# The decay and bias rows of heads 9 to 20 loaded from ScalarE's queue, behind the exponential of the preceding head

## The chip, the cores and the metric

One Trainium2 chip, all 8 cores. Each core computes 128 of the 1,024 output rows and runs the same program on its own slice of the inputs. The metric is the device time in microseconds of the slowest core; 407.47 us is the median of three runs of the kernel before.

## What is computed

One layer of a streaming encoder with 24 heads of width 64 in three groups of eight, on an input of 1,024 rows by 1,024 columns:

```
h = rmsnorm(x, norm_g);  proj = h @ w_in          # q, k, v, gate of three groups, 8 forget logits
stick-breaking: w = sigmoid(z) * prod(1 - sigmoid(z) of the later keys),   z = q k / 8
chunked:        p = softmax(q k / 8 + bias[clipped relative position]),    own chunk and 8 before
forgetting:     p = softmax(q k / 8 + cum[t] - cum[s]),  cum = cumsum(log_sigmoid(f + b_forget))
x + concat(o_group * silu(gate_group)) @ w_out
```

q and k of the last two groups pass an RMS norm per head. All matrix products are float32, split into a high and a low part and summed over three products.

## The kernel before, in words

The 24 heads run in six units of four heads: two stick-breaking units (heads 0 to 7), two forgetting units (heads 8 to 15), two band units of the chunked group (heads 16 to 23). `UNIT` holds that order. While the heads of one unit go through scores, softmax and values, TensorE projects the keys and values of the next unit, block by block of 128 rows. TensorE is given 1,002 matrix products of line 1310 alone, so the heads' small steps are strung between long stretches of projection.

The order of everything is a table of times, `AT`, from which `plan()` makes one list of steps, `PLAN`. Every engine and SP's queue walks through that same list and emits its own part of each step, in program order. Semaphores say when an operation may go; nothing is reordered at run time.

A forgetting or band head n goes like this:

- **rows to be added**: 128 rows of decay (1,024 columns, 512 KB, one row of DRAM scratch broadcast to 128 partitions) or of band bias (640 columns, 320 KB) are loaded into the one buffer `rb`. SP does it in its step `bias` (lines 698 to 712). It waits on `s_z` of head n - 1, since that head's rows lie in the same buffer until they have been added.
- for a forgetting head GpSimd masks the last block of `rb` (line 808), in its own program order.
- **scores** on TensorE (line 1400), then on VectorE the sum of scores and rows with its maximum (line 1167) and the sign change of the maximum (line 1171), which posts `s_z`.
- **exponential** on ScalarE (line 999), which waits on `s_z`.
- transposes (`pturn`, line 1409), their copies (1009, 1194), values (1422), gate and mix.

GpSimd also takes the power for the norm of each key block (`kmr`, line 775, for queries 797) and scales the keys (`rawkv`, line 779); TensorE then transposes those keys (line 1370). In GpSimd's order these stand behind the mask of line 808.

The weights come in chunks of 256 KB through a ring of seven buffers, `wraw` (`NRAW = 7`). SP loads a chunk (line 665) as soon as the low part of the chunk seven before it has been split off by VectorE (line 1069) or GpSimd (line 752). The loads stand in SP's program among the `bias` steps, so whatever parks SP at a `bias` step parks the weight loads behind it. ScalarE copies a chunk's high part (line 875) before VectorE takes its low part.

```
sp.wait_ge(*((s_z, SOFT[n - 1] + 1) if n - 1 in SOFT else (s_w, WEIGH[n - 1] + 1)))
...
nc.scalar.activation(zs(n), zs(n), ACT.Exp, bias=small[:, n % 4, 0:1],
```

Of the kernel before, what the change touches and what calls it, by code (L numbers as in the profile page):

```python
# [21 lines left out]
ACT = mybir.ActivationFunctionType  # L22
# [3 lines left out]
P = 128  # L26
SEQ = 1024
# [13 lines left out]
KT = DM // P  # L41
# [4 lines left out]
STICK, BAND, FOX = 0, 1, 2  # L46
# [4 lines left out]
HU = 4  # L51
# [3 lines left out]
LAST = HEADS - HU  # L55
# [16 lines left out]
def grp(u):  # L72
    return UNIT[u][0]
# [44 lines left out]
      "woe": 0.907, "woek": 0.254}  # L118

def plan():
    timed = []

    def at(t, *step):
        timed.append((t, len(timed), step))

    def when(name, u):

# [128 lines left out]
    for t, s in loads[NRAW:]:  # L257
        at(t, "load", *s[1:])
    timed.sort()
    return [s for _, _, s in timed]  # L260

PLAN = plan()

def order(*kinds):

    return {s: i for i, s in enumerate(s for s in PLAN if s[0] in kinds)}

# [45 lines left out]
assert [s[1] for s in PLAN if s[0] == "rs"] == list(range(NB // 2))  # L315
assert [s[2:] for s in CHUNKS if s[1] == "wo"] == [s[1:] for s in PLAN if s[0] == "wolo"] == WO
assert [s[1:] for s in PLAN if s[0] == "wo"] == WO
assert list(VEV) == sorted(VEV)
assert all([s for s in PLAN if s[0] == kind] == sorted(s for s in PLAN if s[0] == kind)
           for kind in ("scores", "pturn", "recip", "weigh", "bias", "gather", "qev", "qturn", "qg", "kvev"))  # L320
# [53 lines left out]
def build(nc, xT, xn, own, w_kvf, w_kv, w_qg, w_o, xfirst, consts, band_bias, out):  # L374
    decay_d = nc.dram_tensor("decay_scratch", (HG, SEQ), F32).ap()

    with ExitStack() as ctx:
# [198 lines left out]
        def added(n):  # L576

            return late_bias[:, n - LAST - 1, :] if n > LAST else rb[:, 0:width(n)]

        def bias_there(n):  # L580

            return (s_late[n - LAST - 1], 16) if n > LAST else (s_bias, 16 * (SOFT[n] + 1))

        def split_v(n):

            b0 = first_block(n)
            return late_v[:, n - LAST, :, :] if n >= LAST else vst[:, n % 2, b0:NB, :]
# [67 lines left out]
        @block.sync  # L655
        def _(sp):
            def load_chunk(c):
                if c >= len(CHUNKS):
                    return
                _, what, u, k = CHUNKS[c]  # L660
                src = {"kv": lambda: w_kvf[k] if u == FU else w_kv[u - (u > FU), k], "qg": lambda: w_qg[u, k],
                       "wo": lambda: w_o[u, k]}[what]()
                if c >= NRAW:
                    sp.wait_ge(*split_done(c - NRAW))
                sp.dma_start(chunk_raw(c), src).then_inc(s_raw[c % NRAW], 16)

            def load_x(i):
                if i >= len(XORD):
                    return
                _, k, h = list(XORD)[i]  # L670
                if i >= XS:
                    sp.wait_ge(s_xlo, i - XS + 1)
                c0 = 2 * P if i == 0 else 0
                sp.dma_start(xraw[i % XS][:, c0:HALF], xT[k, :, h * HALF + c0:(h + 1) * HALF]).then_inc(s_x[i % XS], 16)

            sp.dma_start(x0[:, :], xfirst).then_inc(s_xa, 16)
            sp.dma_start(wraw[:, 0, UW:2 * UW], w_kv[0, 0, :, UW:2 * UW]).then_inc(s_wa[1], 16)
            for i in range(XS):
                load_x(i)
                if i:  # L680
                    load_chunk(i)
            for step in PLAN:
                kind = step[0]
                if kind == "x":
                    load_x(XORD[step] + XS)
                    if XORD[step] + XS < NRAW:
                        load_chunk(XORD[step] + XS)
                if kind == "load":
                    load_chunk(CHUNK[("chunk",) + step[1:]])
                if kind == "rowload":  # L690
                    b = step[1]
                    if b >= 2:
                        sp.wait_ge(s_sq, b - 1)
                    sp.dma_start(rowbuf[b % 2], xn[b]).then_inc(s_row[b % 2], 16)
                if kind == "decay":
                    sp.wait_ge(s_evac, TURN["fturn",] + 1)
                    sp.dma_start(decay_d.rearrange("h (b t) -> (h b) t", t=P), decs).then_inc(s_fd, 16)
                if kind == "bias":
                    n = step[1]
                    if n == HU * FOX0:  # L700
                        sp.wait_ge(s_fd, 16)
                    elif n > LAST:
                        sp.wait_ge(s_vlo, LAST)
                        sp.wait_ge(*weights_turned(LAST - 1))
                    else:
                        sp.wait_ge(*((s_z, SOFT[n - 1] + 1) if n - 1 in SOFT else (s_w, WEIGH[n - 1] + 1)))
                    u, i = divmod(n, HU)
                    hd = HU * UNIT[u][1] + i
                    if grp(u) == FOX:
                        sp.dma_start(rb[:, 0:SEQ], decay_d[hd:hd + 1, :].broadcast_to([P, SEQ])).then_inc(s_bias, 16)  # L710
                    else:
                        sp.dma_start(added(n), band_bias[hd]).then_inc(bias_there(n)[0], 16)
                if kind == "resid":
                    sp.wait_ge(s_z, SOFT[LAST] + 1)
                    sp.dma_start(ores, own).then_inc(s_res, 16)
                if kind == "out":
                    c = step[1]
                    sp.wait_ge(s_sum, c + 1)
                    sp.dma_start(out[:, c * HALF:(c + 1) * HALF], ores[:, c * HALF:(c + 1) * HALF]).then_inc(s_out, 16)
            sp.wait_ge(s_out, 32)  # L720

        @block.gpsimd
        def _(pool):
# [18 lines left out]
            pool.wait_ge(s_xhi, 4)  # L742
            nc.gpsimd.dma_start(cst[:, :], consts).then_inc(s_gain, 16)
            pool.wait_ge(s_const, 3)
            for step in PLAN:
                kind = step[0]
                if kind == "wolo" and pool_splits(("chunk", "wo") + step[1:]):

# [80 lines left out]
        def _(act):  # L829
# [5 lines left out]
            for i in range(2):  # L835
                act.wait_ge(s_wa[i], 16)
                nc.scalar.activation(wkv[:, 0, 0, i * UW:(i + 1) * UW], wraw[:, 0, i * UW:(i + 1) * UW], ACT.Copy).then_inc(s_wah, 1)
            for step in PLAN:
                kind = step[0]
                if kind == "x":  # L840
                    _, k, h = step
# [152 lines left out]
                if kind == "soft" and step[1] in SOFT:  # L994
                    n = step[1]
                    act.wait_ge(s_z, SOFT[n] + 1)
                    if SOFT[n] >= 4:
                        act.wait_ge(s_rd, SOFT[n] - 3)
                    nc.scalar.activation(zs(n), zs(n), ACT.Exp, bias=small[:, n % 4, 0:1],  # L999
                                         accum_out=small[:, n % 4, 1:2]).then_inc(s_exp, 1)  # L1000
                if kind == "pturn":
                    _, n, h = step
                    m = TURN[step]
                    if n > LAST:
                        act.wait_ge(s_scores, LAST + 3 if n == LAST + 3 else LAST)
                    elif n:
                        act.wait_ge(s_pv, PVAL["values", n - 1, h] + 1)
                    act.wait_ge(s_turn, m + 1)
                    nc.scalar.activation(turned_part(n, h, 0), from_turn(n, h, m), ACT.Copy).then_inc(s_hi, 1)  # L1009
# [29 lines left out]
        def _(dve):  # L1039
# [7 lines left out]
            for i in range(2):  # L1047
# [1 line left out]
                dve.wait_ge(s_wah, i + 1)  # L1049
                nc.vector.tensor_tensor(wkv[:, 0, 1, cols], wraw[:, 0, cols], wkv[:, 0, 0, cols].bitcast(F32),  # L1050
                                        ALU.subtract).then_inc(s_wal, 1)
            for step in PLAN:
                kind = step[0]
                if kind == "x":
                    _, k, h = step
# [450 lines left out]
```

## Time and profile before

| | |
|---|---|
| runs | 407.42, 407.47, 408.68 us; median 407.47 |
| the profiled execution | 407.96 us |
| its longest span from first to last instruction | 405.7 us (core 6) |
| spans of the other cores | 403.1, 404.9, 388.3, 390.4, 389.1, 390.5 (cores 0 to 5), 404.9 (core 7) |
| busy, core 6: TensorE, ScalarE, VectorE, GpSimd | 388.9, 260.1, 248.2, 121.8 us |
| chain that ended last: TensorE | 84% of the span |
| same chain: DMA `rb<-decay_scratch` | 1.5% |

Cores 0, 1, 6 and 7 had a mean granted TensorE clock of 0.918 to 0.924 and cores 2 to 5 of 0.995, so the four slower cores decide the time. On core 6 the granted clock is below 0.9 only in the first 172 us; from there to the last slices it is 0.99 or 1.00. The steps that the change touches lie behind 205 us.

A row of a timeline gives start and duration in us, then engine and line, and in brackets how long the engine had been idle and who ended that. "SPq" and "ACTq" are the queues of SP and ScalarE, on which DMAs are issued.

### The profile page before, as it was taken

What the parts mean: (1) busy time and instruction counts of PE and PEld (TensorE: products, weight loads), DVE (VectorE), ACT (ScalarE), POOL (GpSimd) and SP (SyncE); (2) the same over time, 40 slices, a digit from 0 to 9 for tenths busy, and PEclk for the clock granted to TensorE, in tenths of its full rate; (3) what the DMA queues carried; (4) which work ended last, traced back from release to release, by engine and by line L of the source; (5) the groups of instructions that cost most, each with busy time, mean ns of one, the idle gap of its engine ahead of it and who ended that gap; (6) DMA issues with size and microseconds to landing.
All of it is one profiled execution on the core that took longest, in us unless ns stands there. A gap on an engine that the chain in (4) does not pass through costs nothing.

```text
span 405.7 us, 6165 instructions; the slowest of 8 cores (388.3 to 405.7 us)
## 1 busy us (share of the span) xinstructions
PE 388.9 (96%) x2102; PEld 333.9 (82%) x2102; DVE 248.2 (61%) x485; ACT 260.1 (64%) x518; POOL 121.8 (30%) x154
## 2 busy tenths in 40 slices
PE   8999999999999999999999989999999979889795
PEld 5788888999999988888888868887887769879683
DVE  3545329445365755575795655587657877675674
ACT  5656588745544857567697545577666796785660
POOL 1011120022033034323462222433323257453063
PEclk9888888888888888899999999999999999999989
DMA  7999657200011510061061335136355672516451
GB/s 202 291 311 278 184 163 183 79 26 27 26 32 28 125 53 2 3 182 55 26 179 48 98 65 193 42 89 198 78 165 173 167 186 87 159 33 164 151 147 53
DMA packets 23902, 48.19 MB, mean 119 GB/s; under 512 B 2672, under 2 KB 3264, under 8 KB 23872
## 3 DMA queue, kind: packets, MB, share of 16 engines
q1 hardware_dynamic: 23696, 47.66, 41.8%
q8 instruction: 17, 0.28, 0.3%
q10 hardware_dynamic: 144, 0.13, 0.1%
q14 instruction: 13, 0.11, 0.1%
q0 software_dynamic: 32, 0.01, 0.1%
HBM read 47.23 MB, written 0.56 MB: 118 GB/s over the span
## 4 chain that ended last, share of the span: by engine, by line
PE 84%; DVE 7%; ACT 4%; issue 2%; DMA 2%; POOL 0%; ACTq 0%; DVEq 0%; POOLq 0%
PE ps L1310 46%; PE ps L1357 8%; PE ps L1328 6%; PE ps L1400 5%; PE ps L1422 4%; PE ps L1409 4%; PE ps L1443 4%; PE ps L1370 2%; PE ps L1342 2%; DVE wkv L1069 2%; DMA rb<-decay_scratch 2%; DVE z L1167 1%; PE ps L1252 1%; DVE kst L1116 1%; DVE kst L1114 1%
## 5 line engine op out<-in xcount | busy, mean ns | idle before, releaser
L1310 PE MATMUL ps<-wkv,xs 128*128 128x512 f32 (+2 forms) x1002 | 236.8, 380 | 0.0
L1310 PEld LDWEIGHTS ps<-wkv,xs 128*128 128x128 f32 x1002 | 177.3, 202 | 26.6 <-DVE wkv L1069 0.4
L1069 DVE TENSOR_TENSOR wqg<-wraw,wqg 128x512 fp32r<-128x512 f32 x48 | 34.6, 720 | 23.8 <-ACT wqg L875 23.3
L1357 PE MATMUL ps<-wqg,xs 128*128 128x512 f32 x144 | 44.2, 417 | 2.7 <-DVE wqg L1069 2.7
L775 POOL TENSOR_TENSOR kmr<-kms,mhalf 128x4 f32<-128x4 f32 x26 | 28.7, 1103 | 56.3 <-DVE kms L1084 56.1
L1194 DVE TENSOR_TENSOR pt<-ps,pt 128x512 fp32r<-128x512 f32 (+1 forms) x42 | 26.7, 641 | 28.9 <-ACT pt L1009 28.3
L1009 ACT ACTIVATE pt<-ps 128x512 fp32r<-128x512 f32 (+1 forms) x42 | 23.3, 560 | 29.5 <-PE ps L1409 29.1
L813 POOL TENSOR_TENSOR z<-z,rb 128x1024 f32<-128x1024 f32 x8 | 18.2, 2272 | 77.0 <-DVE rb L1188 77.0
L875 ACT ACTIVATE wqg<-wraw 128x512 fp32r<-128x512 f32 x52 | 32.6, 628 | 9.0 <-DMA wraw<-w_qg 7.6
L1069 DVE TENSOR_TENSOR wkv<-wraw,wkv 128x512 fp32r<-128x512 f32 (+1 forms) x51 | 35.1, 710 | 3.6 <-ACT wkv L875 3.1
L1116 DVE SCALAR_TENSOR_TENSOR kst<-ps,cst,kst 64x256 fp32r<-64x256 f32 x52 | 25.1, 483 | 16.8 <-ACT kst L958 15.8
L1357 PEld LDWEIGHTS ps<-wqg,xs 128*128 128x128 f32 x144 | 27.4, 201 | 9.5 <-DVE wqg L1069 3.7
L875 ACT ACTIVATE wkv<-wraw 128x512 fp32r<-128x512 f32 (+1 forms) x55 | 33.0, 629 | 1.8 <-DMA wraw<-w_kv 1.5
L958 ACT ACTIVATE kst<-ps,cst 64x256 fp32r<-64x256 f32 x52 | 24.3, 467 | 14.9 <-PE ps L1370 14.5
L1328 PE MATMUL ps<-wkv,xs 128*128 128x256 f32 x192 | 31.1, 310 | 0.0
L999 ACT ACTIVATE z<-z,small 128x1024 f32<-128x1024 f32 (+1 forms) x12 | 12.5, 1045 | 26.3 <-DVE small L1171 26.3
L1328 PEld LDWEIGHTS ps<-wkv,xs 128*128 128x128 f32 x192 | 28.5, 221 | 0.6
L1114 DVE TENSOR_TENSOR kst<-ps,kst 64x256 fp32r<-64x256 f32 x32 | 13.5, 422 | 22.1 <-ACT kst L956 21.5
L1400 PE MATMUL ps<-kst,qst 128*128 128x512 f32 (+1 forms) x96 | 25.6, 390 | 1.0 <-DVE kst L1116 1.0
L1422 PE MATMUL ps<-pt,vst 128*128 128x256 f32 x148 | 25.5, 293 | 0.0
L1422 PEld LDWEIGHTS ps<-pt,vst 128*128 128x128 f32 x148 | 22.5, 197 | 2.1
L1409 PE MATMUL ps<-ident,z 128*128 128x128 f32 x148 | 23.5, 282 | 0.0
(141 smaller groups left out, 531.6 us busy)
## 6 DMA issues: line engine op xcount, KB each, us to landing
wraw<-w_qg SPq DMA_DIRECT2D x48, 256.0 KB, 4.8
wraw<-w_kv SPq DMA_DIRECT2D x39, 256.0 KB, 4.7
wraw<-w_o SPq DMA_DIRECT2D x24, 256.0 KB, 4.6
rb<-decay_scratch SPq DMA_DIRECT2D x8, 512.0 KB, 6.2
rawkv<-xT SPq DMA_DIRECT2D x15, 256.0 KB, 6.9
wraw<-w_kvf SPq DMA_DIRECT2D x8, 260.0 KB, 7.0
z<-xn SPq DMA_DIRECT2D x4, 512.0 KB, 6.2
rb<-xn SPq DMA_DIRECT2D x4, 512.0 KB, 8.4
```

Source lines behind the costliest of these rows:

```text
L775: nc.gpsimd.tensor_tensor(kmr[:, i % 4, :], kms[:, :], mhalf[:, 0:HU], ALU.pow).then_inc(s_kmr, 1)
L875: nc.scalar.activation(hi, shaped(chunk_raw(c), hi), ACT.Copy).then_inc(s_whi, 1)
L958: ins = nc.scalar.activation(dst, src, ACT.Copy, scale=gain_of(u, 1)[rows, :])
L1069: nc.vector.tensor_tensor(lo, shaped(chunk_raw(c), lo), hi.bitcast(F32), ALU.subtract).then_inc(s_wlo, 1)
L1116: ins = nc.vector.scalar_tensor_tensor(out=dst, in0=src, scalar=gain_of(u, 1)[rows, :], in1=hi, op0=ALU.mult, op1=ALU.subtract)
L1194: nc.vector.tensor_tensor(turned_part(n, h, 1), from_turn(n, h, m), turned_part(n, h, 0).bitcast(F32), ALU.subtract).then_inc(s_evac, 1)
L1310: ins = nc.tensor.matmul(ps[:, at, 0:w0], xk, wkv[:, k, w, 0:w0], **flags)
L1328: ins = nc.tensor.matmul(ps[:, 0, 0:UW], xs[:, x, k, b * P:(b + 1) * P], wkv[:, k, w, UW + HG:KVW], start=(k == 0 and q == 0), stop=(k == ...
L1357: ins = nc.tensor.matmul(psQ, xs[:, x, k, OWN * P:SEQ], wqg[:, k % 2, w, :], start=(k == 0 and q == 0), stop=(k == KT - 1 and q == 2))
L1400: ins = nc.tensor.matmul(psS[:, (h + 1) * HALF - wh:(h + 1) * HALF], qst[:, part, i, :], kst[:, place, at:at + wh], start=(part == 0), sto ...
L1409: ins = nc.tensor.transpose(psT(m)[:, j * P:(j + 1) * P], zs(n)[:, at:at + P], ident[:, :])
L1422: ins = nc.tensor.matmul(psO[:, i * UW:(i + 1) * UW].rearrange("p (v q) -> p v q", q=P), split_v(n)[:, b - bl[0], :], w, start=(b == bl[0] ...
```

## The change

SP no longer loads the rows of heads 9 to 20. ScalarE issues each of those twelve loads right behind the exponential of the head before, with no wait of its own; the exponential's wait on `s_z` is what stands ahead of it. SP keeps head 8 (with a wait on `s_w` of head 7 added) and heads 21 to 23, which have buffers of their own.

```diff
-            for step in PLAN:
+            for step in queue("SP"):
...
                     if n == HU * FOX0:
                         sp.wait_ge(s_fd, 16)
+                        sp.wait_ge(s_w, WEIGH[n - 1] + 1)
+                        sp.dma_start(added(n), bias_source(n)).then_inc(s_bias, 16)
                     elif n > LAST:
                         sp.wait_ge(s_vlo, LAST)
                         sp.wait_ge(*weights_turned(LAST - 1))
-                    else:
-                        sp.wait_ge(*((s_z, SOFT[n - 1] + 1) if n - 1 in SOFT else (s_w, WEIGH[n - 1] + 1)))
-                    u, i = divmod(n, HU)
-                    hd = HU * UNIT[u][1] + i
-                    if grp(u) == FOX:
-                        sp.dma_start(rb[:, 0:SEQ], decay_d[hd:hd + 1, :].broadcast_to([P, SEQ])).then_inc(s_bias, 16)
-                    else:
-                        sp.dma_start(added(n), band_bias[hd]).then_inc(bias_there(n)[0], 16)
+                        sp.dma_start(added(n), bias_source(n)).then_inc(bias_there(n)[0], 16)
...
                     nc.scalar.activation(zs(n), zs(n), ACT.Exp, bias=small[:, n % 4, 0:1],
                                          accum_out=small[:, n % 4, 1:2]).then_inc(s_exp, 1)
+                    if n < LAST:
+
+                        nc.scalar.dma_start(added(n + 1), bias_source(n + 1)).then_inc(s_bias, 16)
```

`bias_source(n)` is the source expression that stood in SP's branch. The diff also brings tables `NUDGE`, `SHIFT` and `GROUP` and a function `queue(engine)` that could shift steps of one engine; every entry of `SHIFT` is 0.0 and `NUDGE` is empty, so each engine still walks through `PLAN` as it was. The programs of TensorE, VectorE and GpSimd are the same instruction for instruction.

SP's queue before, from the last weight loads ahead of head 8 (L665 a weight chunk, L710 the rows of a head: 8 and 9, then 10, then 11):

```order
L665 DMA wraw<-w_qg 128x512 x3
L710 DMA rb<-decay_scratch 128x1024 x2
L665 DMA wraw<-w_qg 128x512 x2
L710 DMA rb<-decay_scratch 128x1024
L665 DMA wraw<-w_qg 128x512 x2
L710 DMA rb<-decay_scratch 128x1024
L665 DMA wraw<-w_qg 128x512
L665 DMA wraw<-w_kv 128x512 x2
```

SP's queue now, at the same place (lines 702 and 740 of the changed file are these loads):

```order
L702 DMA wraw<-w_qg 128x512 x3
L740 DMA rb<-decay_scratch 128x1024
L702 DMA wraw<-w_qg 128x512 x5
L702 DMA wraw<-w_kv 128x512 x2
L702 DMA wraw<-w_qg 128x512
L702 DMA wraw<-w_kv 128x512 x3
```

Only head 8's rows are left among the weight loads; the chunks that stood behind the rows of heads 9, 10 and 11 now follow each other.

ScalarE's program before, around the exponential of head 14 (L999), with the weight chunk of line 875 ahead of it and behind it:

```order
L1009 ACTIVATE pt<-ps 128x4x128 x2
L875 ACTIVATE wqg<-wraw 128x512
L999 ACTIVATE z,small<-z,small 128x1024
L875 ACTIVATE wqg<-wraw 128x512
L958 ACTIVATE kst<-ps,cst 64x2x128 x2
L875 ACTIVATE wqg<-wraw 128x512
```

ScalarE's program now, at the same place:

```order
L1044 ACTIVATE pt<-ps 128x4x128 x2
L907 ACTIVATE wqg<-wraw 128x512
L1031 ACTIVATE z,small<-z,small 128x1024
L1035 DMA rb<-decay_scratch 128x1024
L907 ACTIVATE wqg<-wraw 128x512
L990 ACTIVATE kst<-ps,cst 64x2x128 x2
```

The load of head 15's rows stands between the exponential of head 14 and the next weight chunk. The other eleven stand in the same way behind the exponentials of heads 8 to 13 and 15 to 19.

## Rows read from the trace of the kernel before

**Rows 1.** Cores: span and mean granted TensorE clock.
```profile
core 0: 403.1 us, clock 0.919
core 1: 404.9 us, clock 0.918
core 6: 405.7 us, clock 0.921
```

**Rows 2.** Chain that ended last, core 6, 290 to 345 us: start, duration, what.
```profile
295.58 6.28 DMA rb<-decay_scratch
...
308.19 0.53 ACT wqg L875
```

**Rows 3.** Timeline of SP's queue, core 6, 190 to 310 us.
```profile
230.16 0.33 SPq L710 DMA_DIRECT2D rb<-decay_scratch  x1
230.53 0.91 SPq L665 DMA_DIRECT2D wraw<-w_qg  x2
...
273.90 0.43 SPq L710 DMA_DIRECT2D rb<-decay_scratch  x1
...
306.95 0.33 SPq L710 DMA_DIRECT2D rb<-decay_scratch  x1
```

**Rows 4.** Timeline of GpSimd, core 6, 205 to 320 us.
```profile
237.66 0.29 POOL L808 TENSOR_SCALAR_AFFINE_SELECT rb<-rb 128x128 f32<-128x128 f32 x1 [9.57 <-DMA rb<-decay_scratch]
...
239.00 0.61 POOL L779 TENSOR_TENSOR rawkv<-rawkv,kmr 128x256 f32<-128x256 f32 x1
...
302.00 0.29 POOL L808 TENSOR_SCALAR_AFFINE_SELECT rb<-rb 128x128 f32<-128x128 f32 x1 [7.48 <-DMA rb<-decay_scratch]
...
312.14 0.29 POOL L808 TENSOR_SCALAR_AFFINE_SELECT rb<-rb 128x128 f32<-128x128 f32 x1 [5.95 <-DMA rb<-decay_scratch]
```

**Rows 5.** Timeline of TensorE, core 6, 215 to 340 us.
```profile
239.76 0.41 PE L1370 MATMUL ps<-ident,rawkv 128*128 128x128 f32 x2 [1.42 <-DVE pt L1194]
...
305.74 0.93 PE L1357 MATMUL ps<-wqg,xs 128*128 128x512 f32 x3 [0.34 <-DVE wqg L1069]
...
309.50 0.95 PE L1357 MATMUL ps<-wqg,xs 128*128 128x512 f32 x3 [0.16 <-DVE wqg L1069]
...
333.85 0.96 PE L1400 MATMUL ps<-kst,qst 128*128 128x128 f32 x4 [0.98 <-DVE kst L1116]
```

**Rows 6.** Timeline of VectorE, core 6, 207 to 292 us.
```profile
208.44 0.68 DVE L1069 TENSOR_TENSOR wkv<-wraw,wkv 128x512 fp32r<-128x512 f32 x1
...
227.69 0.95 DVE L1069 TENSOR_TENSOR wqg<-wraw,wqg 128x512 fp32r<-128x512 f32 x1
...
290.51 0.68 DVE L1069 TENSOR_TENSOR wqg<-wraw,wqg 128x512 fp32r<-128x512 f32 x1
```

**Rows 7.** Core 0: SP's queue, GpSimd and TensorE, one row of each timeline.
```profile
230.36 0.33 SPq L710 DMA_DIRECT2D rb<-decay_scratch  x1
235.47 0.45 POOL L808 TENSOR_SCALAR_AFFINE_SELECT rb<-rb 128x128 f32<-128x128 f32 x1 [7.91 <-DMA rb<-decay_scratch]
331.09 0.95 PE L1400 MATMUL ps<-kst,qst 128*128 128x128 f32 x4 [0.99 <-DVE kst L1116]
```

**Rows 8.** Core 1: the same, with its key transpose behind head 10's mask.
```profile
230.99 0.33 SPq L710 DMA_DIRECT2D rb<-decay_scratch  x1
239.36 0.41 PE L1370 MATMUL ps<-ident,rawkv 128*128 128x128 f32 x2 [0.20 <-POOL rawkv L779]
333.26 0.95 PE L1400 MATMUL ps<-kst,qst 128*128 128x128 f32 x4 [0.98 <-DVE kst L1116]
```

**Rows 9.** Timeline of ScalarE, core 6: the exponential of head 14.
```profile
306.95 1.15 ACT L999 ACTIVATE z<-z,small 128x1024 f32<-128x1024 f32 x1 [4.01 <-DVE small L1171]
```

**Rows 10.** Line 830: the one DMA of the kernel that ScalarE issues.
```profile
L830 ACTq DMA_DIRECT2D wraw<-w_kv x1: 402/402/402, 0.8 to 0.8; - x1
```

**Rows 11.** DMA issues of the page: count, KB each, median us to landing.
```profile
wraw<-w_qg SPq DMA_DIRECT2D x48, 256.0 KB, 4.8
```

**Rows 12.** Busy time by stretch, core 6 (us, then busy of PE, PEld, DVE, ACT, POOL).
```profile
257.00:285.00 28.00, 28.00 (x140) 22.86 (x139) 20.92 (x39) 20.91 (x43) 9.40 (x15) 1.00 0.37 104
```

More of the change, by code:

```diff
@@ L118 @@
       "woe": 0.907, "woek": 0.254}
+NUDGE = {}
+SHIFT = {"SP load": 0.0, "SP bias": 0.0, "SP rowload": 0.0,
+         "POOL wolo": 0.0, "POOL norm": 0.0, "POOL bias": 0.0, "POOL weigh": 0.0, "POOL gather": 0.0, "POOL mixhi": 0.0,
+         "ACT rows": 0.0, "ACT chunk": 0.0, "ACT norm": 0.0, "ACT vev": 0.0, "ACT turn": 0.0, "ACT soft": 0.0,
+         "ACT vsplit": 0.0, "ACT gather": 0.0, "ACT mixhi": 0.0,
+         "DVE chunk": 0.0, "DVE norm": 0.0, "DVE turn": 0.0, "DVE soft": 0.0, "DVE recip": 0.0, "DVE weigh": 0.0,
+         "DVE vsplit": 0.0, "DVE gfin": 0.0, "DVE gather": 0.0, "DVE mixhi": 0.0}
+GROUP = {"kturn": "turn", "qturn": "turn", "fturn": "turn", "pturn": "turn", "gturn": "turn",
+         "kvev": "norm", "knorm": "norm", "qev": "norm", "kscale": "norm", "qscale": "norm"}
 def plan():
@@ L124, in at @@
     def at(t, *step):
-        timed.append((t, len(timed), step))
+        timed.append((t + NUDGE.get(step, 0.0), len(timed), step))
     def when(name, u):
@@ L259, in plan, with queue, place @@
     timed.sort()
-    return [s for _, _, s in timed]
-PLAN = plan()
+    return [(t, s) for t, _, s in timed]
+TIMED = plan()
+PLAN = [s for _, s in TIMED]
+def queue(engine):
+    def place(i):
+        t, s = TIMED[i]
+        kind = "chunk" if s[0] == "wolo" and engine == "DVE" else s[0]
+        return t + SHIFT.get(f"{engine} {GROUP.get(kind, kind)}", 0.0), i
+    return [PLAN[i] for i in sorted(range(len(PLAN)), key=place)]
 def order(*kinds):
@@ L317 @@
 assert [s[1:] for s in PLAN if s[0] == "wo"] == WO
+PROJ = order("proj")
+assert [s for s in PROJ if s[1] or s[2] >= FIRST] == sorted(s for s in PROJ if s[1] or s[2] >= FIRST)
+assert all(PROJ["proj", 0, b, k] < PROJ["proj", 0, b, k + 1] for b in range(FIRST) for k in range(KT - 1))
+assert all(PROJ["proj", 0, b // 4 * 4, k] <= PROJ["proj", 0, b, k] for b in range(FIRST) for k in range(KT))
+assert PROJ["proj", 0, 2, 0] < PROJ["proj", 0, 3, 0]
+assert list(order("projv")) == sorted(order("projv"))
 assert list(VEV) == sorted(VEV)
@@ L582, in bias_there, with bias_source @@
             return (s_late[n - LAST - 1], 16) if n > LAST else (s_bias, 16 * (SOFT[n] + 1))
+        def bias_source(n):
+            u, i = divmod(n, HU)
+            hd = HU * UNIT[u][1] + i
+            return decay_d[hd:hd + 1, :].broadcast_to([P, SEQ]) if grp(u) == FOX else band_bias[hd]
         def split_v(n):
@@ L744, in _ @@
             pool.wait_ge(s_const, 3)
-            for step in PLAN:
+            for step in queue("POOL"):
                 kind = step[0]
@@ L837, in _ @@
                 nc.scalar.activation(wkv[:, 0, 0, i * UW:(i + 1) * UW], wraw[:, 0, i * UW:(i + 1) * UW], ACT.Copy).then_inc(s_wah, 1)
-            for step in PLAN:
+            for step in queue("ACT"):
                 kind = step[0]
@@ L1051, in _ @@
                                         ALU.subtract).then_inc(s_wal, 1)
-            for step in PLAN:
+            for step in queue("DVE"):
                 kind = step[0]
```

## The prediction

> **What bounds the kernel now.** I read the cores first [rows 1], since the time is that of the slowest core. Cores 6, 1 and 0 end at 405.7, 404.9 and 403.1 us at the same granted clock (0.918 to 0.921), so the 2.6 us between core 6 and core 0 are not clock: core 0 runs the same program with fewer stalls, and it is my yardstick below. The chain that ended last is 84% TensorE; the one long piece in it that the change touches is the load of head 14's rows, 6.28 us from 295.58 us on [rows 2]. TensorE's timeline then says what such a load costs: small waits, each a release that came late [rows 5].
>
> Two heads matter. **Head 10**: SP issues its rows at 230.16 us [rows 3], GpSimd's mask starts at 237.66, so they took 7.50 us. GpSimd had idled 9.57 us for them, and behind the mask, in program order, stand the power and the scaling of a key block, which ends at 239.00 + 0.61 = 239.61 us [rows 4]. TensorE's transpose of that block starts at 239.76 after 1.42 us of idling [rows 5]. The page blames VectorE's `pt`, but the transpose needs only the copy before that one; on core 1 the same wait, 0.20 us there, is put down to GpSimd's `rawkv` [rows 8]. **Head 14**: issued at 295.58, mask at 302.00, 6.42 us [rows 2, 4]. The power for the queries' norm stands behind that mask, VectorE stands behind the power, and the chain goes on through head 14's sum, its exponential and the weight chunk copied right behind it (308.19) to TensorE at 309.50 [rows 2, 5]. TensorE's waits there are 0.34 and 0.16 us.
>
> **What the change removes.** The issue of the twelve loads moves from SP to ScalarE; SP no longer parks at `s_z`. The two weight loads that went right behind head 10's rows, at 230.53 [rows 3], were held by that alone. The first of them reuses a buffer whose low part was split by 208.44 + 0.68 = 209.12 us [rows 6], 21 us earlier. Now SP issues a chunk when its buffer is free. The last split before head 10's issue ends at 227.69 + 0.95 = 228.64, so one load starts 1.5 us ahead of those rows, instead of two right behind them. For head 14 the last split before ends at 290.51 + 0.68 = 291.19 [rows 6]; a chunk takes 4.8 us to land [rows 11], so at 295.58 it has all but landed, where several loads used to follow at once.
>
> What does that give? The nearest rows for a load with no weight load right behind it are head 15's: issued at 306.95, mask at 312.14, 5.19 us [rows 3, 4]. On core 0 head 10's rows took 235.47 - 230.36 = 5.11 us even with the two loads behind [rows 7]. Upper bound: no better than today, 7.50 and 6.42. I take 5.2 to 5.7, since head 15 is the same transfer on the same core. Head 10's key block is then ready some 2 us earlier, more than the 1.42 us wait, and head 14's about 1.2 us earlier, more than 0.34 + 0.16. By TensorE's waits core 6 gains 1.42 + 0.34 + 0.16 = 1.92 us.
>
> A second account goes by the yardstick. From the issue of head 10's rows to the scores of head 16 core 6 needs 333.85 - 230.16 = 103.69 us, core 1 333.26 - 230.99 = 102.27, core 0 331.09 - 230.36 = 100.73 [rows 3, 5, 7, 8]. With core 0's interval core 6 would gain 2.96 us and core 1 1.54.
>
> **What it adds.** Twelve issues on ScalarE. The only one the kernel has there took 402 ns [rows 10]; SP's take 0.33 or 0.43 us [rows 3]. Bounds: nothing, if the issue runs while the exponential computes (1.15 us for a forgetting head [rows 9], less for a band head with its 640 columns in place of 1,024), or about 0.4 us each between the exponential and ScalarE's next operation. Before head 14's exponential ScalarE is idle for 4.01 us and starts at once when `s_z` comes [rows 9]; so the issue, standing right behind, comes within a tenth of a microsecond of the moment at which SP issues today. I take nothing, as the row shows an engine with empty hands that only waits for `s_z`, and the 0.40 us of the issue fit into 1.15. The other eleven stand alike, and none of the exponentials is followed by work that must start before it ends.
>
 No run here shows it yet; by it the issue costs nothing, and its opposite is the third rival.
>
> **What moves for nothing.** Head 12's rows go much earlier, since SP reached that step only at 273.90 [rows 3], behind weight loads whose buffers were not free; head 16's too. Between 257 and 285 us TensorE is busy 28.00 of 28.00 us [rows 12], so head 12's early rows meet no wait. The weight chunks that now come early meet no wait either: where TensorE waits for a chunk in this stretch, it is for VectorE's split of it [rows 5], which waits for ScalarE's turn and not for a transfer. GpSimd's other waits for a mask shrink too, but they are idle time of an engine that is not the bound. Head 8's added wait is met long before. Heads 21 to 23 stay.
>
> **Sum**, against the profiled execution (407.96 us, 2.26 over its span of 405.7; 0.49 over the median of the runs). By waits: core 6 405.7 - 1.92 = 403.8, core 1 404.9 less 0.20 at head 10 and about 0.5 at head 14 = 404.2, which is then the slowest, a gain of 1.5 us. By core 0's interval: core 6 402.7, core 1 403.4, core 0 403.1, a gain of 2.3 us. The middle is 1.9: 406.06 for the profiled execution, 405.6 us on the scale of the median. A measurement of this kernel can tell about 0.3%, 1.2 us, from no change: faster means below 406.2, slower above 408.7.
>
> **Rivals.**
>
> 1. *The loads land no sooner (no change, 407.4 us).* All 128 copies read one 4 KB row of DRAM, and core 0's 5.11 us with the same two loads behind [rows 7] speak for another cause than the weight loads, such as a neighbour core's traffic. Against it: head 15's 5.19 us on core 6 [rows 3, 4]. If it is so, the 7.50 and 6.42 us stay and the gain is 0 to 0.5 us: 407.0 to 407.5. The Trainium skill ("DMA: Bandwidth & Descriptors", Issuing engines are not separate DMA queues) speaks for this rival: issuing from several engines saves only the sequencer's time, as all run on the same 16 DMA engines.
>
> 2. *Part of the gain is lost to the next wait (406.3 to 407 us).* TensorE waits again for VectorE's splits behind head 15 and for head 16's keys (0.98 at 333.85 [rows 5]). If those come from VectorE's own backlog and not from TensorE, only half of the 1.9 arrives, 1.0 us. Against: core 0 has the same 0.99 [rows 7] after an interval 2.96 us shorter.
>
> 3. *The issue waits for the exponential and holds ScalarE (slower).* Place: heads 14, 15 and 18, where the chain runs through the exponential and the operation behind it. If the issue starts only when the exponential has ended, the rows go 1.15 us later, head 10's key block and head 14's power come as late as today (5.2 + 1.2 = 6.4 us), and each of the three operations behind an exponential on the chain starts 0.40 us later, 1.2 us in all: 407.5 + 1.2 = 408.7. With landings as long as today's it is 1.15 more at head 10 and 14 each, 411 us. It decides as soon as an issue stands more than 0.3 us behind its exponential's start. For it: nothing in this trace shows an issue behind an activation.
>
> 4. *The change doesn't do what it says:* if SP were held by full buffers anyway, no weight load would move. Against: the buffer free at 209.12 and the load at 230.53.
>
> **Chances.** Forecast 0.60, rival 1 0.16, rival 2 0.10, rival 3 0.12, rival 4 0.02. The predicted time is the forecast's, 405.6. Its own range is 404.3 (a little beyond core 0's interval everywhere) to 406.2. To hold 8 in 10 I reach over rivals 1 and 2: 404.2 to 407.8. Faster: 0.60 and a third of rival 2, 0.63. Same: rivals 1, 4, the rest of 2 and a part of 3, 0.27. Slower: 0.10.
>
> **What would show it.** Right: the twelve issues at the start of their exponentials; weight loads between 209 and 229 us in place of 230.53; masks of heads 10 and 14 at 5.2 to 5.7 us behind the issue on core 6; TensorE's wait before line 1370 near 239 gone, and its waits at 305.7 and 309.5 too; the four slow cores within 1 us of each other. Wrong: an issue more than 1 us behind its exponential's start, a mask still 6.4 to 7.5 us behind the issue, or gaps of 0.3 us and more between an exponential's end and ScalarE's next operation.

## The result: 0.5% faster

The median fell by 2.4 us, from 408.29 us (15 runs) to 405.86 us (13 runs). A few executions run with a group of cores at a clock that has no match on the other side (some of those near 0.81 take 24 us more, one with none at 0.92 takes 14 less); the ratio is of runs that can be compared, and the tables of the experiments leave such executions out. That ratio is 0.9951, 95% interval 0.9930 to 0.9973, so about 2.0 us are gained, where 1.9 had been forecast. The profiled execution took 404.77 us; its slowest cores are 3 and 2.

Cores of the change: span and mean granted TensorE clock.

```profile
core 2: 401.5 us, clock 0.924
core 3: 402.7 us, clock 0.920
```

Since the granted clock moves a core's span by far more than this change does, spans are compared below among cores at a clock between 0.905 and 0.935 alone ("0.92 cores"). The kernel before has a mean of 404.59 us for them beside the first set of experiments and of 404.61 beside the second (36 core spans each, on two chips); the change has 402.78 (92 core spans, all its runs). So the gain at equal clock is 1.8 us.

**The issue.** ScalarE's timeline, core 3, heads 13 and 14 (start, duration, then idle time before and what ended it):

```profile
294.26 1.15 ACT L1031 ACTIVATE z<-z,small 128x1024 f32<-128x1024 f32 x1 [2.83 <-DVE small L1206]
294.27 0.33 ACTq L1035 DMA_DIRECT2D rb<-decay_scratch  x1
...
304.22 1.16 ACT L1031 ACTIVATE z<-z,small 128x1024 f32<-128x1024 f32 x1 [2.61 <-DVE small L1206]
304.23 0.33 ACTq L1035 DMA_DIRECT2D rb<-decay_scratch  x1
...
305.38 0.62 ACT L907 ACTIVATE wqg<-wraw 128x512 fp32r<-128x512 f32 x1
```

The issue starts 0.01 us after its exponential, lasts 0.33 us, and the next weight chunk starts 1.16 us after the exponential's start, as if nothing stood between. All twelve issues on all eight cores start 0.01 us behind theirs.
**The weight loads.** SP's timeline, core 3, around head 10:

```profile
218.19 6.74 SPq L702 DMA_DIRECT2D wraw<-w_kv  x2
228.67 0.33 SPq L702 DMA_DIRECT2D wraw<-w_qg  x1
235.88 12.56 SPq L702 DMA_DIRECT2D wraw<-w_kv  x3
```

The loads come one by one as buffers fall free; the pair right behind head 10's rows [rows 3] is gone, and the last load ahead of them starts 1.8 us before they are issued (at 230.45 us).

**The rows.** GpSimd's timeline, core 3, the masks of heads 10, 14 and 15:

```profile
235.92 0.29 POOL L840 TENSOR_SCALAR_AFFINE_SELECT rb<-rb 128x128 f32<-128x128 f32 x1 [8.51 <-DMA rb<-decay_scratch]
...
299.27 0.29 POOL L840 TENSOR_SCALAR_AFFINE_SELECT rb<-rb 128x128 f32<-128x128 f32 x1 [6.08 <-DMA rb<-decay_scratch]
...
309.84 0.77 POOL L840 TENSOR_SCALAR_AFFINE_SELECT rb<-rb 128x128 f32<-128x128 f32 x1 [6.38 <-DMA rb<-decay_scratch]
```

Head 10's rows were issued at 230.45: 5.47 us to the mask, where core 6 needed 7.50 before [rows 3, 4]. Head 14's: 299.27 - 294.27 = 5.00, where it was 6.42. One core is not enough here, as the cores differ: over the eight cores head 10's rows now take 4.28 to 6.52 us (mean 5.21; before 5.12 to 7.49, mean 6.35) and head 14's 3.46 to 5.00 (mean 4.22; before 4.70 to 6.59, mean 5.94). The page's table of DMA issues has 4.9 us as the median of the seven from ScalarE:

```profile
wraw<-w_qg SPq DMA_DIRECT2D x48, 256.0 KB, 4.5
...
rb<-decay_scratch ACTq DMA_DIRECT2D x7, 512.0 KB, 4.9
```

**TensorE's waits.** TensorE's timeline, core 3. Between 205 and 345 us four waits above 0.15 us are left (the view lists no shorter ones), these three and one of 0.75 us at 343.29:

```profile
320.00 0.98 PE L1392 MATMUL ps<-wqg,xs 128*128 128x512 f32 x3 [0.17 <-DVE wqg L1104]
...
323.66 0.98 PE L1392 MATMUL ps<-wqg,xs 128*128 128x512 f32 x3 [1.63 <-DVE wqg L1104]
...
330.96 0.96 PE L1435 MATMUL ps<-kst,qst 128*128 128x128 f32 x4 [0.99 <-DVE kst L1151]
```

The 1.42, 0.34 and 0.16 us of [rows 5] are gone, and the first of the three was longer before, on core 6:

```profile
322.88 0.96 PE L1357 MATMUL ps<-wqg,xs 128*128 128x512 f32 x3 [0.55 <-DVE wqg L1069]
```

Busy time by stretch on core 3, heads 9 to 10 and heads 13 to 14 (us, busy of PE, PEld, DVE, ACT, POOL, then clock, DMA share, GB/s): TensorE never stops in either.

```profile
230.45:243.98 13.53, 13.53 (x70) 11.26 (x70) 7.98 (x17) 7.75 (x15) 3.50 (x5) 1.00 0.35 73
294.26:304.22 9.96, 9.96 (x54) 8.43 (x53) 6.54 (x15) 6.46 (x13) 4.03 (x6) 1.00 0.17 55
```

From the issue of head 10's rows to head 16's scores core 3 needs 330.96 - 230.45 = 100.51 us. Core 6 needed 103.69 before and core 0, the yardstick, 100.73.

**Where the time came from, on all cores.** The starts of the exponentials are good milestones, because between 205 and 345 us the mean granted clock is 1.00 on every core of the kernel before and of the change. In the kernels of this table no core needs less than 13.4 us from exponential 9 to 10, and most need 13.54; from 13 to 14 the floor is 9.96. The table has the excess over 13.54 us (head 10) and over 9.96 (head 14), the stretch from exponential 14 to 16, and the one from exponential 16 to the end, each as the mean over the eight cores of the profiled execution (from ScalarE's timelines):

| kernel | 9 to 10 | 13 to 14 | 14 to 16 | 16 to end |
|---|---|---|---|---|
| before | 0.39 (up to 1.28) | 0.98 (up to 1.57) | 29.32 | 69.44 |
| the change | 0.04 | 0.00 | 29.31 | 68.96 |
| e1_park_all | 0.93 | 2.19 | 29.29 | 69.20 |
| e2_sp_moved | 0.00 | 0.00 | 29.30 | 68.95 |
| e3_after_exp | 0.35 | 0.29 | 30.49 | 71.16 |
| e4_ahead | 0.00 | 0.27 | 30.10 | 70.26 |
| e5_only_10_14 | 0.00 | 0.99 | 29.34 | 68.89 |
| e6_park_10_14 | 1.87 (up to 2.88) | 1.21 (up to 3.55) | 29.34 | 68.89 |
| e7_heads_9_15 | 0.01 | 0.31 | 29.31 | 68.80 |
| e8_heads_16_20 | 0.11 | 0.80 | 29.34 | 69.30 |

The change takes out head 10's excess, but for 0.32 us left on core 0, and head 14's. Some 0.5 us behind head 16 (69.44 against 68.96) have no such explanation: a kernel that leaves heads 16 to 20 on SP, e5, has them too. One execution each doesn't settle it. A second profiled execution of the change, on another chip (e12 below), keeps 0.07 us at head 10 and 0.30 at head 14, up to 1.12 us on core 3, where head 14's rows took 6.12 us with the weight loads as far away as in the first. So something other than the core's own weight loads can still hold the rows up; what it is was not found.

### The profile page after: what moved, and what is told of

Its sections match the earlier page's. It is cut to its first block, busy times and chain, and to the rows that moved or that the text cites. A ratio compares the mean times of both kernels' runs of the same rounds, so it can differ in the third digit from the quotient of the medians.

```text
span 402.7 us, 6166 instructions; the slowest of 8 cores (386.4 to 402.7 us)
## 1 busy us (share of the span) xinstructions
PE 388.3 (96%) x2102; PEld 334.2 (83%) x2102; DVE 248.3 (62%) x485; ACT 260.0 (65%) x518; POOL 123.1 (31%) x154
## 4 chain that ended last, share of the span: by engine, by line
PE 86%; DVE 6%; ACT 4%; issue 3%; ACTq 0%; DVEq 0%
PE ps L1345 48%; PE ps L1392 8%; PE ps L1363 6%; PE ps L1435 5%; PE ps L1457 5%; PE ps L1444 4%; PE ps L1478 3%; PE ps L1405 2%; DVE wkv L1104 2%; PE ps L1377 1%; PE ps L1287 1%; DVE kst L1151 1%; DVE kst L1149 1%; ACT kst L990 1%; ACT wkv L907 1%
```

## The experiments

Ratios are of medians against the kernel before on the same chip; where a 95% interval stands beside one in this table, it comes from resampling the runs.

| kernel | median, us | before, us | ratio | 0.92 cores, us |
|---|---|---|---|---|
| e1_park_all | 409.73 | 407.27 | 1.006 (1.003 to 1.012) | 406.26 |
| e2_sp_moved | 405.73 | 407.27 | 0.996 (0.994 to 0.998) | 402.81 |
| e3_after_exp | 410.06 | 407.27 | 1.007 (1.004 to 1.009) | 406.65 |
| e4_ahead | 408.12 | 407.27 | 1.002 (0.999 to 1.004) | 405.03 |
| e5_only_10_14 | 406.77 | 408.27 | 0.996 (0.995 to 0.999) | 403.43 |
| e6_park_10_14 | 411.40 | 408.27 | 1.008 (1.007 to 1.011) | 406.40 |
| e7_heads_9_15 | 405.90 | 408.27 | 0.994 (0.993 to 0.997) | 403.09 |
| e8_heads_16_20 | 408.43 | 408.27 | 1.000 (0.999 to 1.003) | 404.53 |

### Is it the queue or the order?

**e1_park_all.** ScalarE issues the rows, and SP still parks at its old steps, without a DMA there:

```diff
                         sp.dma_start(added(n), bias_source(n)).then_inc(bias_there(n)[0], 16)
+                    elif n in (9, 10, 11, 12, 13, 14, 15, 16, 17, 18, 19, 20):
+                        sp.wait_ge(s_z, SOFT[n - 1] + 1)
```

> ScalarE issues the twelve loads as in the change, but SP waits on the same semaphore values at its old bias steps, without a DMA, so the weight loads behind are held and released as before. My theory (what the gain comes from is that weight loads no longer start right behind the rows of heads 10 and 14): the gain is gone or nearly so, ratio to the kernel before 0.998 to 1.001, head 10's rows again take 6.4 to 7.5 us from issue to mask on the slowest core, and TensorE again waits before the key transposes behind that mask. Rival (the queue matters: rows on ScalarE's queue land sooner or start sooner whatever SP does): the ratio stays at the change's 0.995, rows in 5.0 to 5.6 us.

The gain is gone, and more: 1.7 us slower than before on the 0.92 cores, which neither side had foreseen. On core 3 (the slowest; rows of ScalarE's, SP's and GpSimd's timelines) head 14's rows needed 303.28 - 295.26 = 8.02 us:

```profile
295.26 0.35 ACTq L1036 DMA_DIRECT2D rb<-decay_scratch  x1
```
```profile
295.24 1.27 SPq L702 DMA_DIRECT2D wraw<-w_qg  x3
296.56 2.93 SPq L702 DMA_DIRECT2D wraw<-w_kv  x2
299.53 1.04 SPq L702 DMA_DIRECT2D wraw<-w_qg  x1
```
```profile
303.28 0.29 POOL L842 TENSOR_SCALAR_AFFINE_SELECT rb<-rb 128x128 f32<-128x128 f32 x1 [9.09 <-DMA rb<-decay_scratch]
```

Before, six weight loads were released at the same moment too, but stood behind the rows on the same queue, the first 0.37 us later (SP's timeline, core 6):

```profile
295.58 0.33 SPq L710 DMA_DIRECT2D rb<-decay_scratch  x1
295.95 1.38 SPq L665 DMA_DIRECT2D wraw<-w_qg  x3
297.38 0.97 SPq L665 DMA_DIRECT2D wraw<-w_kv  x2
298.39 0.74 SPq L665 DMA_DIRECT2D wraw<-w_qg  x1
```

In e1 the first of them starts 0.02 us ahead of the rows. Whether this head start or the second queue makes e1 slower than the kernel before is not shown.

**e2_sp_moved.** SP issues all rows; its steps stand behind those loads whose buffers are free by then.

```diff
+BEHIND = {9: 65, 10: 67, 11: 69, 12: 70, 13: 84, 14: 86, 15: 87, 16: 94, 17: 105, 18: 107, 19: 107, 20: 107}
...
-            for step in queue("SP"):
+            for step in moved(queue("SP")):
...
+                    elif n not in ():
+                        sp.wait_ge(s_z, SOFT[n - 1] + 1)
+                        sp.dma_start(added(n), bias_source(n)).then_inc(s_bias, 16)
```

`moved` puts the step for head n right behind the load of that chunk number; ScalarE's DMA is taken out.

> ScalarE issues nothing; SP loads all rows, with its wait on s_z, but each of its steps for heads 9 to 20 stands behind those weight loads whose buffers were free by then in the trace of the change. My theory (only the order of rows and weight loads counts, not the queue): the same gain as the change, ratio 0.994 to 0.997, rows of heads 10 and 14 in 5.0 to 5.7 us. Rival (the queue matters): no gain, ratio 0.999 to 1.001, rows in 6.4 to 7.5 us.

402.81 us against the change's 402.78: the whole gain without ScalarE's queue. SP's timeline, core 6 (the slowest), around head 10, and GpSimd's mask 4.69 us behind the issue:

```profile
229.08 0.33 SPq L718 DMA_DIRECT2D wraw<-w_qg  x1
230.84 0.33 SPq L763 DMA_DIRECT2D rb<-decay_scratch  x1
236.39 6.87 SPq L718 DMA_DIRECT2D wraw<-w_kv  x2
```
```profile
235.53 0.29 POOL L859 TENSOR_SCALAR_AFFINE_SELECT rb<-rb 128x128 f32<-128x128 f32 x1 [8.30 <-DMA rb<-decay_scratch]
```

From issue to mask, as means over the eight cores, head 10's and head 14's rows took 6.35 and 5.94 us before, 5.21 and 4.22 in the change, 7.00 and 7.18 in e1 and 4.82 and 4.25 in e2. Together the two experiments show it: it is when the weight loads are released, ahead of the rows or together with them, that makes the gain. The other way in which a parked SP could cost time, a weight chunk that comes too late, can be ruled out: between 205 and 345 us no core of the kernel before or of the change has an engine that waits for a weight load.

The Trainium skill says ("DMA: Bandwidth & Descriptors", Issuing engines are not separate DMA queues) that the DMAs of all issuing engines run on the same 16 DMA engines and that a second issuer saves only the time of issuing. The runs agree in so far as ScalarE's queue in itself gave nothing (402.78 us with it, 402.81 without).

### What would a held ScalarE cost?

**e3_after_exp** (the third rival built on purpose) and **e4_ahead** (the issue ahead of the exponential, so that only the hold is left):

```diff
                     if n < LAST:
+                        act.wait_ge(s_exp, SOFT[n] + 1)
                         nc.scalar.dma_start(added(n + 1), bias_source(n + 1)).then_inc(s_bias, 16)
```

> The change with a wait of ScalarE for its own exponential ahead of each of the twelve issues: what my third rival supposed. Each load goes some 1.2 us later (0.7 for a band head) and ScalarE's next operation 0.35 to 0.4 us later. By the terms of that rival: about 1.2 us slower than the change from ScalarE held on the chain, up to 2 us more where rows then come too late for heads 10 and 14: ratio to the kernel before 0.998 to 1.004. If instead the slack at heads 10 and 14 covers the 1.2 us: ratio 0.995 to 0.997.

```diff
                     act.wait_ge(s_z, SOFT[n] + 1)
+                    if n < LAST:
+                        nc.scalar.dma_start(added(n + 1), bias_source(n + 1)).then_inc(s_bias, 16)
...
-                    if n < LAST:
-                        nc.scalar.dma_start(added(n + 1), bias_source(n + 1)).then_inc(s_bias, 16)
```

> The change with each of the twelve issues between ScalarE's wait on s_z and the exponential, in place of behind it. Rows go at the same moment, the exponential starts later by what an issue costs, about 0.35 us, if an issue takes ScalarE's time when it stands ahead. My theory (an issue behind an activation is hidden by it, ahead of it it is not): exponentials start 0.35 us behind s_z, of which the three on the chain (heads 14, 15, 18) give 0 to 1 us: ratio 0.995 to 0.9985, with all waits of the change unchanged. Rival (it costs nothing either way): 0.995 and no gap ahead of the exponential.

e3 lost 3.87 us against the change on the 0.92 cores and e4 2.25; both more than expected. ScalarE's timeline at head 14, first of e3 (core 5), then of e4 (core 3):

```profile
306.14 1.15 ACT L1031 ACTIVATE z<-z,small 128x1024 f32<-128x1024 f32 x1 [3.45 <-DVE small L1206]
307.20 0.18 ACT L1031 ACTIVATION_READ_ACCUMULATOR z<-z,small 128x1 f32 x1
307.41 0.33 ACTq L1035 DMA_DIRECT2D rb<-decay_scratch  x1
307.84 0.63 ACT L907 ACTIVATE wqg<-wraw 128x512 fp32r<-128x512 f32 x1 [0.46 <-ACT z L1031]
```
```profile
305.40 0.33 ACTq L1030 DMA_DIRECT2D rb<-decay_scratch  x1
305.77 1.15 ACT L1033 ACTIVATE z<-z,small 128x1024 f32<-128x1024 f32 x1 [3.37 <-DVE small L1205]
```

In e3 the next operation comes 1.70 us after the exponential's start, 0.54 later than in the change; in e4 the exponential starts 0.37 us behind the issue. The table of excesses says where that counts: from exponential 14 to 16 e4 needs 0.79 us more than the change (two exponentials), behind 16 1.30 more; e3 1.18 and 2.20 more. Up to exponential 13 neither loses anything to the hold. In e4 each of the five distances between exponentials 14 and 19 is 0.38 to 0.41 us longer than in the change (means over the cores), and the next one is not. So each exponential from 14 to 18 or 19 lies on the chain (2.09 us at 0.37 to 0.4 each are five or six), not the three that I had listed. The lateness of the rows shows in e3's excesses: 0.35 us at head 10, as much as before (0.39), but only 0.29 at head 14 (0.98 before).

**e10_ahead_3** tests that, with the issue ahead for heads 14, 15 and 18 alone. It ran with the next three on another chip, where the cores' clocks lay between 0.95 and 0.99.

```diff
                     act.wait_ge(s_z, SOFT[n] + 1)
+                    if n in (14, 15, 18):
+                        nc.scalar.dma_start(added(n + 1), bias_source(n + 1)).then_inc(s_bias, 16)
```

> The change with the issue ahead of the exponential for heads 14, 15 and 18 alone, the three that my third rival named as lying on the chain. e4_ahead, with all twelve ahead, lost 2.25 us against the change by the mean span of the slow-clock cores. If those three are the chain: all of it, slow-clock cores near 405.0. If the exponentials of heads 13 to 18 all lie on it, as the distances between the issues of e4_ahead suggest (0.39, 0.52, 0.38, 0.39 and 0.41 us longer each): half of it, 1.1 to 1.3 us, slow-clock cores 403.9 to 404.1.

| kernel | median, us | before, us | ratio | at equal clock, us |
|---|---|---|---|---|
| e12_change_again | 398.50 | 400.61 | 0.9947 (0.9909 to 0.9984) | -1.81 |
| e11_heads_13_15 | 398.65 | 400.61 | 0.9951 (0.9917 to 0.9985) | -1.53 |
| e10_ahead_3 | 399.61 | 400.61 | 0.998 (0.9954 to 1.0006) | -0.52 |
| e9_sp_late | 400.61 | 400.61 | 1.000 (0.994 to 1.005) | -0.54 |

The last column is the difference to the kernel before from a straight line of all core spans over their clocks (about -2.2 us for 0.01 of clock), with one offset for each kernel. e10 stands 1.29 us behind the change: a bit over half of e4's 2.25, as the longer list has it. Its profiled execution shows the same thing head by head: against e12 the distance from exponential 14 to 15 is 0.45 us longer and that from 17 to 18 0.38 us, while 15 to 16 and 18 to 19, whose later exponential has no issue ahead of it, are unchanged within 0.02 us. (In its expectation I numbered the exponentials one too low: the longer distances are those behind 14, 15 and so on.)

**e9_sp_late** has the lateness without the hold: e2 with `s_exp` in place of `s_z` in SP's wait.

```diff
-                        sp.wait_ge(s_z, SOFT[n - 1] + 1)
+                        sp.wait_ge(s_exp, SOFT[n - 1] + 1)
```

> The kernel of e2_sp_moved (rows on SP's queue, its steps moved behind the free weight loads), but SP waits for the end of the preceding exponential in place of its start, so each load goes 1.2 us later (0.9 for a band head) and ScalarE is held by nothing. It splits what e3_after_exp lost against the change (3.9 us by the mean span of the slow-clock cores) into lateness and hold; e4_ahead, with the hold alone, lost 2.25. If the two add up: 1.4 to 1.9 us slower than e2_sp_moved, slow-clock cores 404.2 to 404.7, ratio to the kernel before 0.999 to 1.002, and TensorE waits again before the key transposes behind head 10's mask and before the query products behind head 14's. Rival (lateness is covered by slack, the hold is all): as e2_sp_moved, 402.8 and 0.996.

Inconclusive. By the clock line it is 1.27 us slower than the change beside it, close to the 1.6 that the two losses ask for if they add up (3.87 - 2.25), but only five of its executions count, and its profiled execution shows excesses of 0.08 and 0.17 us, no more than those of the change on the same chip (0.07 and 0.30).

**e12_change_again** is the change without an edit.

> The change itself once more, on the chip of the other three, as the yardstick for them: ratio 0.993 to 0.997, slow-clock cores 402.8 on the mean, all issues within 0.02 us of the start of their exponential.

0.9947: the gain is the same on another chip at other clocks. All issues stand 0.01 us behind the start of their exponential. The 402.8 us of the expectation cannot be looked up, as no core of this chip ran at 0.92. Its excess of 0.30 us at head 14 is told above.

### Which heads?

**e5_only_10_14, e7_heads_9_15, e8_heads_16_20, e11_heads_13_15** differ in the set of heads alone, that of e5 here:

```diff
+                    elif n not in (10, 14):
+                        sp.wait_ge(s_z, SOFT[n - 1] + 1)
+                        sp.dma_start(added(n), bias_source(n)).then_inc(s_bias, 16)
...
-                    if n < LAST:
+                    if n < LAST and n + 1 in (10, 14):
```

> Only the rows of heads 10 and 14 are issued by ScalarE, and SP has no step for them; all others stay on SP as before. My theory says these two heads are the whole gain: ratio 0.994 to 0.997, and TensorE's waits behind head 10 and head 14 gone. But SP still parks for heads 9 and 11, and for 13 and 15, so weight loads stand closer to the rows than in the change: if they still collide, rows above 5.7 us and half the gain, 0.997 to 0.999. Rival (the gain is spread over the other ten): ratio 0.999 to 1.001.

1.2 of 1.8 us on the 0.92 cores. Head 10's excess is gone, head 14's stays (0.99): SP still parks for head 13, and the seven weight loads behind that step go out in the 9 us ahead of head 14's rows, which ScalarE issues at 294.32 us. SP's timeline, core 1:

```profile
284.94 0.33 SPq L747 DMA_DIRECT2D rb<-decay_scratch  x1
285.31 2.04 SPq L702 DMA_DIRECT2D wraw<-w_qg  x4
287.39 1.39 SPq L702 DMA_DIRECT2D wraw<-w_kv  x2
289.92 0.33 SPq L702 DMA_DIRECT2D wraw<-w_qg  x1
```

They took 7.0 to 8.9 us to land, so some were still on their way. Head 14's rows took 6.56 us on core 1 and 6.52 on core 4, yet 4.98 on core 7, where seven loads went out in the same way. By its ratio e5 is the first case of the expectation, by its traces the middle one.

> ScalarE issues the rows of the forgetting heads 9 to 15 alone; band heads 16 to 20 stay on SP with their waits. My theory: the whole gain, ratio 0.994 to 0.997. Rival (w_o loads behind heads 16 to 20 matter): a part of it, 0.997 to 0.999.

The whole gain (0.994), though 0.31 us of head 14's excess are left.

> ScalarE issues the rows of the band heads 16 to 20 alone; forgetting heads 9 to 15 stay on SP. My theory: no gain, ratio 0.999 to 1.001. Rival: a part of the change's 0.995, 0.997 to 0.999.

Nothing (1.000), as expected.

> ScalarE issues the rows of heads 13 to 15 alone; all others stay on SP as before. My theory: head 14's part of the gain without head 10's, 0.5 to 0.7 us by the mean span of the slow-clock cores (404.6 to 404.0), ratio 0.998 to 0.9995; head 14's mask 5.7 us or less behind the issue and head 10's 6.4 to 7.5. Rival (head 14 gave nothing): 404.6 and 1.000.

A miss in size: 1.53 of the change's 1.81 us and not 0.5 to 0.7. With e5's 1.2 us that makes more than the 1.8 of the whole, although e5 left head 14's excess and e11 left head 10's (0.76 us on the mean). The two ran on different chips, and how the gain splits between the two heads is not settled. Head 14's rows now take 4.22 and 5.68 us on cores 5 and 6, head 10's wait is still there on core 6:

```profile
229.11 0.41 PE L1407 MATMUL ps<-ident,rawkv 128*128 128x128 f32 x2 [1.41 <-POOL rawkv L814]
```

**e6_park_10_14** holds SP at those two steps alone.

```diff
+                    elif n in (10, 14):
+                        sp.wait_ge(s_z, SOFT[n - 1] + 1)
```

> The change, but SP waits (without a DMA) at its old steps for heads 10 and 14, so the weight loads behind those two steps go right behind the rows again; the other ten steps hold nothing. My theory: gain gone for the most part, ratio 0.998 to 1.001, rows of head 10 in 6.4 to 7.5 us. Rival (holding elsewhere made it): ratio 0.995.

The slowest by its median, 3.6 us behind the change on the 0.92 cores. SP's timeline on core 7 suggests why: a park that stands alone gathers more loads than the same park in a row of twelve (seven here, two behind head 10's rows before [rows 3]).

```profile
230.52 1.27 SPq L702 DMA_DIRECT2D wraw<-w_qg  x3
231.84 3.15 SPq L702 DMA_DIRECT2D wraw<-w_kv  x2
235.02 0.94 SPq L702 DMA_DIRECT2D wraw<-w_qg  x1
236.00 16.70 SPq L702 DMA_DIRECT2D wraw<-w_kv  x3
```
```profile
239.04 0.29 POOL L842 TENSOR_SCALAR_AFFINE_SELECT rb<-rb 128x128 f32<-128x128 f32 x1 [11.64 <-DMA rb<-decay_scratch]
```

Seven weight loads start between 230.5 and 236.0 us, the rows issued at 230.53, and 8.51 us to the mask. TensorE then waits 2.45 us at head 10's key transposes and 2.50 us at head 14.

## Why the prediction was right, and where not

- **Bounds and places.** Right: what could be placed of the gain lies at heads 10 and 14 (1.3 us of excess on the mean of the cores), and the band heads gave none (e7, e8). Some 0.5 us behind head 16 stay open. Forecast 5.2 to 5.7 us for both loads; measured 5.47 and 5.00 on core 3 and 5.21 and 4.22 on the mean of the cores, so head 14's was better than the range. The range took the nearest transfer for granted and not the spread between cores, which is wider (4.28 to 6.52 us for head 10).
- **The time, 405.6 us.** Partly luck: it was reckoned from a median of 407.47 us over three runs, and over 15 runs that kernel has 408.29. From there the same 1.9 us would have given 406.4, against 405.86 measured. The gain is the firmer number, 1.8 us at equal clock and 2.0 by the ratio.
- **The gain by TensorE's waits, 1.92 us on core 6.** This term was too small, at head 14: the 0.34 + 0.16 us that TensorE's timeline shows there understate it. The exponential of head 14 came 306.95 - 295.58 = 11.37 us after the issue of its rows [rows 2, 9] and now comes 304.22 - 294.27 = 9.95 us after it, so 1.42 us went there (other core, same clock). Part of that shows only at a later wait, 0.55 us at 322.88 before and 0.17 us at 320.00 now. e11's 1.53 us point the same way, with the reserve made there.
- **The yardstick, 2.96 us on core 6.** Right: the slowest core now needs 100.51 us where core 0 needed 100.73 and core 6 103.69. The sum of 1.9 us was the middle of the two accounts and fits the kernel (1.8 us on the mean of the 0.92 cores) though core 6 of the profiled execution had some 3 us to lose. That the middle fits so closely is luck: nothing in the trace spoke for the middle.
- **The issues at nothing.** Right, with 0.01 us behind the exponential's start and no gap behind its end.
- **Rival 1, the loads land no sooner.** Wrong for this change. But its doubt stands: before, cores 0 and 2 had no excess at head 10 or 14 with the same loads right behind, and cores 1 and 3 had 1.32 us at 14. e1 and e2 show the weight loads as the cause on the mean of the cores; why some cores escape, and why head 14's rows were late on four cores of e12 (excess 0.36 to 1.12 us) with no weight load issued in the 4 us ahead of them, was not settled. A neighbour core's traffic, which this rival named, was not tested.
- **Rival 2.** Half the gain was not lost: the waits at 323.66 and 330.96 stayed as they were (1.63 and 0.99) and moved forward with the rest.
- **Rival 3.** It did not come, and its price was too low in one term: five or six exponentials lie on the chain and not three. Built on purpose it costs 3.9 us against the change, which puts the case at 409.5, inside its 408.7 to 411. That is two errors that make up for each other: the hold was priced at 1.2 us and e4 lost 2.25 to it, while head 14's excess came to 0.29 us and not to the 0.98 of before.
- **"The four slow cores within 1 us of each other."** Not testable as put: only two cores had the lower clock, 1.2 us apart. In the 15 runs of the change with four or more 0.92 cores these lie 0.5 to 2.3 us apart, and within 1 us in three of them, so the sign asked for too much.
- **Weight loads between 209 and 229 us.** Right: 218.19 (two) and 228.67.

## What to carry to other kernels

A wait in an in-order DMA queue delays every load behind it and, worse, can release them all in the moment in which the urgent transfer starts; look at what such a step gathers, then give the urgent transfer another queue or put its step behind the loads that can already go. Moving the issue alone, with the park left in place, was worse here than doing nothing (e1, 1.006). To price a late transfer, measure from one milestone to the next and compare cores; the two waits of TensorE next to head 14 showed about a third of what it cost (0.50 of 1.42 us).

## What was unexpected

- The same rows against the same weight loads came later on two queues than on one: the mean excess at head 14 is 2.19 us in e1 and 0.98 before. The first weight load also started 0.39 us earlier against the rows, and the two causes were not told apart.
- An issue behind a running activation costs ScalarE nothing, ahead of it 0.37 us (e4), and behind a wait for its end 0.54 us (e3).
- In e4 the issue also carried a table load with it. Before head 8's exponential the change loads the table while it waits for `s_z`, at 217.43 us; e4 does it behind the issue, 1.28 us on that exponential's path. Nothing behind it comes later for that: from the issue at head 8 to the issue at head 9 it is 10.41 us in both kernels. ScalarE's timeline of e4, core 3:

```profile
220.80 0.34 ACTq L1030 DMA_DIRECT2D rb<-decay_scratch  x1
221.17 1.28 ACT L1033 ACT_TABLE_LOAD   x1 [2.99 <-DVE small L1205]
222.46 1.15 ACT L1033 ACTIVATE z<-z,small 128x1024 f32<-128x1024 f32 x1
```
